# Output projection from split operands, and earlier loads of the first branch tiles

### Which function is being tuned?

```python
proj = rms_norm(x, norm1) @ w_in     # q/k/v, decays, attention q/k/v, gates
o_a = delta_rule(...)                # gated DeltaNet branch, (T, 512)
o_b = attention(...)                 # dilated window branch, (T, 256)
merged = sigmoid(gate_a) * (o_a @ w_br_a) + sigmoid(gate_b) * (o_b @ w_br_b)
x = x + merged @ w_out               # (1024 x 1024): the output projection
h2 = rms_norm(x, norm2)
x = x + square(relu(h2 @ w_up)) @ w_down
y = rms_norm(x, final_norm)
```

### What was edited?

Each `out` product is now a wide one of the weight's high half with the high and low halves of `mg` side by side (264 columns), and a narrow one of the weight's low half with the high half of `mg` (132 columns). The two halves of the bank are added on VectorE, so emptying has two additions. ScalarE copies each `out` tile to `oH`; VectorE subtracts for `oL`, and for tiles 1, 4 and 7 GpSimd does. `oH` and `oL` have two buffers each. The merged activations are split per tile into `mgS` by ScalarE and VectorE. The loads of branch tiles 0 to 3 are issued among those of the last gate tiles, and `xo` after the second `out` tile.

```diff
+OUT_LOW_ON_POOL = (1, 4, 7)
+def out_low(i):
+    on_pool = i in OUT_LOW_ON_POOL
+    return "o_low_p" if on_pool else "o_low_v", sum(1 for x in range(i + 1) if (x in OUT_LOW_ON_POOL) == on_pool)
@@ make_order, last part of a job
+            if kind == "br_a" and i:
+                order.append(("mgsplit", i - 1))
+            if kind == "br_a" and i >= KD - SPLIT:
+                order.append(("osplit", i - KD + SPLIT))
             order.append(("empty", j))
+            if kind == "br_b" and i == KD - 1:
+                order.append(("mgsplit", i))
+            if kind == "out" and i + SPLIT < KD:
+                order.append(("osplit", i + SPLIT))
@@
+LATE_RING_FREE = next(JOBS[ev[1]][3][0] for ev in ORDER[ORDER.index(("pt_s", 1)):] if ev[0] == "part" and ev[2] == 0)
@@ load_tile
+                elif OUT <= before < UP:
+                    name, n = out_low(before - OUT)
+                    sp.wait_ge(sem(name), n)
@@ program_sync
-            for w in range(Q0 + RAW, OUT):
+            for w in range(Q0 + RAW, BR):
                 load_tile(sp, w)
+                if 0 <= w - LATE_RING_FREE - RAW < RAW:
+                    load_tile(sp, BR + w - LATE_RING_FREE - RAW)
...
-            sp.wait_ge(sem("s_made"), NU)
-            sp.dma_start(xo[:], a["xo"]).then_inc(sem("xo_in"), 16)
-            for w in range(OUT, NTILE):
+            for w in range(BR + RAW, NTILE):
                 load_tile(sp, w)
+                if w == OUT + 1:
+                    sp.wait_ge(sem("s_made"), NU)
+                    sp.dma_start(xo[:], a["xo"]).then_inc(sem("xo_in"), 16)
@@ dense_part
+                if kind == "out":
+                    pe.wait_ge(sem(out_low(i)[0]), out_low(i)[1])
+            if kind == "out" and i == 0:
+                pe.wait_ge(sem("mg_low"), k + 1)
-                elif kind == "out":
-                    pe.wait_ge(sem("mg_made"), KD)
+            elif kind == "out":
+                PE.matmul(bank[:, 0:2 * OWN], oH[:, i % SPLIT, k], mgS[:, k], start=(k == 0), stop=False)
+                ins = PE.matmul(bank[:, 0:OWN], oL[:, i % SPLIT, k], mgS[:, k, 0], start=False, stop=(k == KD - 1))
@@ ScalarE
+                elif ev[0] == "mgsplit":
+                    act.wait_ge(sem("mg_made"), ev[1] + 1)
+                    A.activation(mgS[:, ev[1], 0], mg[:, ev[1]], ACT.Copy).then_inc(sem("mg_high"), 1)
+                elif ev[0] == "osplit":
+                    i = ev[1]
+                    name, n = raw_in(OUT + i)
+                    act.wait_ge(sem(name), n)
+                    if i == 0:
+                        act.wait_ge(sem("pvs_done"), 1)
+                    if i >= SPLIT:
+                        act.wait_ge(sem("seg_done"), TILE_SEG[OUT + i - SPLIT])
+                    A.activation(oH[:, i % SPLIT], raw_tile(OUT + i), ACT.Copy).then_inc(sem("o_high"), 1)
@@ VectorE, empty of out
-                V.tensor_tensor(x1[:, m], bank, xo[:, m], ALU.add).then_inc(sem("emptied_v"), 1)
+                own_v.link(dve, V.tensor_tensor(x1[:, m], bank, xo[:, m], ALU.add))
+                V.tensor_tensor(x1[:, m], dense[JOB_BANK[j]][:, OWN:2 * OWN], x1[:, m], ALU.add).then_inc(sem("emptied_v"), 1)
@@ VectorE
+                elif ev[0] == "mgsplit":
+                    dve.wait_ge(sem("mg_high"), ev[1] + 1)
+                    V.tensor_tensor(mgS[:, ev[1], 1], mg[:, ev[1]], mgS[:, ev[1], 0].bitcast(F32), ALU.subtract).then_inc(sem("mg_low"), 1)
+                elif ev[0] == "osplit" and ev[1] not in OUT_LOW_ON_POOL:
+                    dve.wait_ge(sem("o_high"), ev[1] + 1)
+                    V.tensor_tensor(oL[:, ev[1] % SPLIT], raw_tile(OUT + ev[1]), oH[:, ev[1] % SPLIT].bitcast(F32), ALU.subtract).then_inc(sem("o_low_v"), 1)
@@ GpSimd
+                elif ev[0] == "osplit" and ev[1] in OUT_LOW_ON_POOL:
+                    pool.wait_ge(sem("o_high"), ev[1] + 1)
+                    G.tensor_tensor(oL[:, ev[1] % SPLIT], raw_tile(OUT + ev[1]), oH[:, ev[1] % SPLIT].bitcast(F32), ALU.subtract).then_inc(sem("o_low_p"), 1)
```

More of the change, by code:

```diff
@@ L570, in build @@
         sc = ExitStack()
+        oH, oL = sb("oH", [P, SPLIT, KD, P], F32R, sc), sb("oL", [P, SPLIT, KD, P], F32R, sc)
+        sc.close()
+        sc = ExitStack()
         uu = sb("uu", [P, DFF // P, OWN], F32, sc)
@@ L615, in build @@
         prod = tc[:].rearrange("p n j -> p (n j)")
+        sc = ExitStack()
+        mgS = sb("mgS", [P, KD, 2, OWN], F32R, sc)
+        sc.close()
         amat = sb("amat", [P, NU - 1, NH, P])
@@ L815, in dense_part @@
                 kk = k - ks[0] + KD * tiles.index(w)
-                x = {"br_a": osq, "br_b": ob, "out": mg, "up": h2, "down": uu}.get(kind)
+                x = {"br_a": osq, "br_b": ob, "up": h2, "down": uu}.get(kind)
                 x = hown[:, kk, 0 if kind == "q" else PREV:OWNP] if x is None else x[:, kk]
```

### Where does the old version spend its time?

One profiled execution on the slowest core, in us unless ns is written; L12 is line 12 of the kernel. 1 busy time (PEld: TensorE's weight loads), 2 busy tenths in 40 slices (PEclk: granted clock), 3 DMA queues, 4 the chain that ended last, 5 costly groups with the idle time before them and its releaser, 6 DMA issues.

```text
span 585.3 us, 10274 instructions; the slowest of 8 cores (579.2 to 585.3 us)
## 1 busy us (share of the span) xinstructions
PE 542.7 (93%) x4321; PEld 501.3 (86%) x4321; DVE 274.8 (47%) x575; ACT 179.9 (31%) x421; POOL 71.4 (12%) x53
## 2 busy tenths in 40 slices
PE   0999999999969999888989998999998999999996
PEld 0689999999959989775678776799998999999995
DVE  1976757979799960155666764200122211100001
ACT  4933254242332123234353435032510311100001
POOL 0105114532233011100011000000000100000000
PEclk9999999999979999996799998699898999999999
DMA  8961351121124030595000000055499998888870
GB/s 191 272 151 54 60 178 38 39 71 36 37 73 139 7 139 10 171 217 151 1 2 2 1 1 19 19 181 180 139 284 329 317 300 293 292 275 288 291 253 37
DMA packets 28137, 81.06 MB, mean 138 GB/s; under 512 B 5212, under 2 KB 9868, under 8 KB 27916
## 3 DMA queue, kind: packets, MB, share of 16 engines
q1 hardware_dynamic: 25720, 77.71, 43.7%
q10 hardware_dynamic: 2372, 2.70, 2.0%
HBM read 78.44 MB, written 3.26 MB: 140 GB/s over the span
## 4 chain that ended last, share of the span: by engine, by line
PE 81%; DVE 7%; ACT 4%; DMA 4%; issue 2%; POOL 1%; SPq 0%; DVEq 0%; ACTq 0%
PE dense L819 30%; PE dense L812 22%; PE dense L802 9%; PE work L1034 3%; PE dense L1018 2%; DMA wR_late<-in_wbig 2%; DMA rows<-in_x 2%; PE dense L949 2%; PE dense L938 2%; PE dense L944 1%; DVE blk_a L1379 1%; PE work L838 1%; PE dense L1025 1%; DVE wL L755 1%; POOL wL L751 1%
## 5 line engine op out<-in xcount | busy, mean ns | idle before, releaser
L812 PE MATMUL dense<-hH,wH 128*128 128x342 f32 (+3 forms) x288 | 94.3, 328 | 5.8 <-DVE kT L1500 5.8
L812 PE MATMUL dense<-hL,wH 128*128 128x342 f32 (+3 forms) x288 | 92.6, 321 | 0.0
L812 PE MATMUL dense<-hH,wL 128*128 128x342 f32 (+3 forms) x288 | 92.5, 321 | 0.0
L819 PE MATMUL dense<-hown,wR 128*128 128x132 f32 (+1 forms) x480 | 64.0, 291 | 0.2
L819 PEld LDWEIGHTS dense<-hown,wR 128*128 128x128 f32 x480 | 60.4, 202 | 2.0 <-issue 1.4
L812 PEld LDWEIGHTS dense<-hH,wH 128*128 128x128 f32 x288 | 55.9, 194 | 7.2 <-DVE kT L1500 6.1
L812 PEld LDWEIGHTS dense<-hL,wH 128*128 128x128 f32 x288 | 55.8, 194 | 0.2
L812 PEld LDWEIGHTS dense<-hH,wL 128*128 128x128 f32 x288 | 55.7, 193 | 0.0
L751 POOL TENSOR_TENSOR wL<-wR,wH 128x1024 fp32r<-128x1024 f32 x16 | 38.2, 2392 | 135.9 <-ACT wH L747 135.9
L802 PE MATMUL dense<-wH,hH 128*128 128x256 f32 (+1 forms) x144 | 40.6, 282 | 2.6 <-DVE wL L755 2.4
L802 PE MATMUL dense<-wL,hH 128*128 128x256 f32 (+1 forms) x144 | 40.3, 280 | 0.0
(11 more groups left out here) (270 smaller groups left out, 926.2 us busy)
## 6 DMA issues: line engine op xcount, KB each, us to landing
wR<-in_wbig SPq DMA_DIRECT2D x86, 512.0 KB, 5.0
wR_late<-in_wbig SPq DMA_DIRECT2D x36, 512.0 KB, 5.4
rows<-in_x SPq DMA_DIRECT2D x4, 684.0 KB, 14.8
growb<-grow_d ACTq DMA_DIRECT2D x1, 1536.0 KB, 13.0
wR_late<-in_wbr SPq DMA_DIRECT2D x4, 384.0 KB, 8.1
wR<-in_wbr SPq DMA_DIRECT2D x4, 384.0 KB, 10.2
rows<-in_x SPq DMA_DIRECT2D x2, 688.0 KB, 9.3
out_win<-in_cw SPq DMA_DIRECT2D x2, 512.0 KB
```

The lines of the kernel that those rows point to most:

```text
L812: ins = PE.matmul(bank[0:m, 0:hi - lo], x, y[:, k, lo:hi], start=(k == 0 and t == 0), stop=(k == KD - 1 and t == len(terms) - 1))
L819: ins = PE.matmul(bank[:, 0:n], raw_tile(w)[:, k], x, start=(p == 0), stop=(p == len(parts) - 1))
```

### How long did it take before?

| what | value |
|---|---|
| time, 3 runs | 588.23 us median, 587.79 lowest, 613.4 highest |
| the profiled execution | 587.13 us, span 585.3 us on the slowest core (579.2 to 585.3) |
| busy, share of the span | PE 93%, PEld 86%, DVE 47%, ACT 31%, POOL 12% |
| chain that ended last, by engine | PE 81%, DVE 7%, ACT 4%, DMA 4% |
| 443 to 446 us | PE busy 0.82 of 3.00 us, granted clock 1.00, DMA share 0.98 |
| 446 to 448 us | PE busy 1.82 of 2.00 us, granted clock 0.51, DMA share 1.00 |
| 448 to 450 us | PE busy 2.00 of 2.00 us, granted clock 0.64, DMA share 0.94 |
| 450 to 462 us | PE busy 12.00 of 12.00 us, granted clock 1.00, DMA share 1.00 |

### What did the forecast say?

The weight-splitting engines were taken to become the limit in the output projection, ending it at 472 to 475 us against 462.4: 10 to 13 us more, perhaps 1 for the next stage, giving 601 us, range 595 to 607.

### Faster or slower?

Run time went up by 3.8%.

The changed kernel takes 611.75 us (median of 4 runs) against 589.3 us before: 1.038 times as long, 95% interval 1.034 to 1.042, about 22 us slower. The profiled execution took 612.38 us, with spans of 601.2 to 610.6 us against 579.2 to 585.3 before. In some executions the cores of one die (0 to 3 or 4 to 7) are granted a lower clock than the others and take longer; the ratio above leaves these out, and on one chip of the experiments, where cores 0 to 3 were so nearly always, cores 4 to 7 are compared as well.

A forecast was written before the change was run, and what follows sets the result against it.

The forecast's parts named there:

- the weight splits stand in one line with the emptying of the banks: Output projection: ScalarE empties tile i before copying tile i+2, VectorE then subtracts, so the weight engines become the limit; 10 to 13 us more.
- a cycle by way of VectorE: Output projection: addition, square and copy h, emptying, weight copy and subtraction take 0.6 + 0.6 + 1.05 + 1.25, about 3.5 us.
- 24 to 27 was forecast: Output tiles 0 to 7: VectorE cycles 10.6, GpSimd's part 9.4, hops 0.6, exposed products 3.3 to about 6 us.
- the change removes the DMA wait by the earlier branch loads: Start of the output projection: the 2.36 us wait for the first weight tile goes, as branch tiles load earlier.
- some 18.6 us from the last branch product's end to the last output product: Output projection before the change: from about 443.8 us to about 462.4 us, taken as the baseline.
- Output tile 0 ends near 448 us: Start of the output projection: splitting tile 0 among the branches delays the last merged halves, so tile 0 ends near 448 us.
- Perhaps 1 us more for a slow start of the next stage: MLP after the output projection: its 115 us stay, with perhaps 1 us more for a slow start.
- 1.5 to 1.9 us a tile: Output projection: assumed pace of the wide and narrow products at full pace, as no row had the narrow shape.
- the 1.84 of the forecast: Output projection before the change: us a tile at full pace, from four tiles in 7.36 us.

### Why was the prediction wrong?

The direction and the main mechanism were right: 601 us (595 to 607) and a slowdown were forecast, 611.75 was measured. Of some 10 us that it fell short, one effect was left out altogether and two terms were mis-sized.

**The main cause of the slowdown, forecast in kind: the weight splits stand in one line with the emptying of the banks, and TensorE waits for them.** The stretch from the last branch product to the first MLP product took 33.6 us on the median core, against 15.8 before. With the weight splits left out, the new products kept and the loads in the old order it took 16.7 us, and on cores 4 to 7 the kernel was as fast as before (592.1 against 591.7 us, median span). With the copies of ScalarE merely moved ahead of its emptying it took 25.2 us, against 32.6 in the changed kernel on the same chip, and the kernel 618.0 instead of 627.4 us (8.0 us less on cores 4 to 7). On core 6, the slowest, TensorE's own time grew by 18.4 us (34.3 against 15.9): 8.9 us more waiting (10.1 against 1.2), and 9.5 us more of products, some 0.6 by their new form and the rest by a lower clock. The two are not two causes side by side. Where a tile of products took 3.7 us at half the clock, the line of splits took 3.5 us a tile too, so a faster TensorE would mostly have waited. An estimate of what the clock added to that line, from the same core's timeline: 0.4 us (an addition that waited for products), 1.1 and 1.7 us (tiles 4 and 7, which TensorE waited for and then took 3.2 and 3.7 us over, against 2.05 at full clock), some 3 us.

**The step that a cycle by way of VectorE (empty a tile, copy the next but one, subtract) is about 3.5 us, longer than a tile's products, held.** The copies of ScalarE started 3.5, 3.9, 2.9, 5.1 and 3.4 us apart; the 2.9 and 5.1 belong to the tile that GpSimd subtracts, and the 3.9 holds the 0.4 us above. From the end of tile 0 to the end of tile 7 it took 27.3 us where 24 to 27 was forecast, 24 at full clock and 27 with TensorE's clock falling in the pauses. The upper end is the right one: the granted clock was 0.50 from 460 to 465 us and 0.66 to 0.68 to 475 us.

**The step that failed outright: "the change removes the DMA wait by the earlier branch loads".** It did remove the wait of the first output tile, but it made others among the gates, which the forecast had at zero. The 384 KB loads were issued alternately with the 512 KB loads of the last gate tiles. The waits in the changed kernel, slowest core:

```profile
428.42 2.04 PE L855 MATMUL dense<-hown,wR 128*128 128x132 f32 x16 [0.89 <-DMA wR<-in_wbig]
...
431.67 2.04 PE L855 MATMUL dense<-hown,wR 128*128 128x132 f32 x16 [1.22 <-DMA wR<-in_wbig]
...
435.30 2.04 PE L855 MATMUL dense<-hown,wR 128*128 128x132 f32 x16 [1.59 <-DMA wR<-in_wbig]
```

The last gates took 24.9 instead of 20.6 us on the median core, 4.3 us more. The sum was there to be done: in those microseconds a gate tile and a branch tile, 896 KB, were issued per 1.8 us of products, about 500 GB/s, and in the kernel before no core moved more than 355 GB/s in any 5 us between 415 and 435 us. The moved loads alone, in the kernel before, cost 1.0051 times the time (1.0029 to 1.0073), about 3 us, with the last gates at 25.7 us.

**The baseline, some 18.6 us from the last branch product's end to the last output product, was core 0's number only.** Core 0 waited 2.36 us for the first output tile and then ran at a halved clock. The other seven waited 0.8 to 1.3 us and lost no clock; core 6 waited 1.2 us and ran its first four tiles in 7.44 us, where core 0 took 9.03. The baseline was 15.8 us on the median core, so the forecast began 2.8 us too high. On core 0 itself the stage grew by 15.5 us, on the median by 17.8.

**"Output tile 0 ends near 448 us", 4.2 us after the last branch product, was mis-sized: it ended 6.6 us after.** The forecast had the split of tile 0 in the way of the last merged halves. The split of tile 1 stood there too. VectorE had to make the last low half of the merged activations while GpSimd subtracted for tile 1:

```profile
455.73 2.34 POOL L1785 TENSOR_TENSOR oL<-wR_late,oH 128x1024 fp32r<-128x1024 f32 x1 [126.80 <-ACT oH L1401]
...
456.14 2.08 DVE L1682 TENSOR_TENSOR mgS<-mg,mgS 128x132 fp32r<-128x132 f32 x1 [0.38 <-ACT mgS L1392]
```

The same instruction took 0.29 to 0.30 us for the seven tiles before. It starts 0.41 us after GpSimd's subtraction and ends 0.15 us after it: VectorE was held up until GpSimd was done. By the Trainium skill, SBUF — State Buffer, section "SBUF: two separate sides", VectorE and GpSimd share a pair of SBUF ports as an exclusive lock: between a VectorE instruction with two SBUF inputs and a GpSimd instruction that reads SBUF, whichever starts first keeps the pair to its end and the other blocks fully. The trace agrees, with 2.08 us in place of 0.29. But the lock is not what the delay hangs on: with all subtractions on VectorE the last low half took 0.30 us, and TensorE waited 2.2 to 2.6 us for it all the same (2.5 in the changed kernel), as VectorE's own subtraction for tile 1 came first. The place of tile 1's split in the order is the cause.

**"Perhaps 1 us more for a slow start of the next stage" was right.** The MLP took 124.0 us against 122.9, and on core 6 the granted clock was 0.61 from 485 to 490 us.

**That the products would not be cheaper was left open (1.5 to 1.9 us a tile) and is settled.** Without splits a tile took 1.88 us from start to start at full clock, against 1.80 before; the 1.84 of the forecast, four tiles in 7.36 us, holds the tail of the last product. The f32 product and the pair of wide and narrow ones have the same two records and two weight loads a part, and take 0.225 and 0.235 us. By the Trainium skill, TensorE: Matmul & The Clock Gate, section "LDWEIGHTS (loading the stationary operand)", a weight load takes about its number of columns / 1.2 in ns, whatever the contraction dimension; for 128 columns that is an estimate of 107 ns. In the trace the records follow each other 0.1125 us apart before and 0.1175 in the new form, just above it, while a weight load's own record lasts 0.19 us and overlaps the next. That the load is what sets the pace was not tried by itself.

### What carries over to other kernels?

Before splitting operands to make products cheaper, measure the pace of the new products on TensorE with the splits left out: two products a part took 0.225 us here in the old form and 0.235 in the new, so there was nothing to win, and the splits could only cost. Where all engines walk one list of events, write out the cycle of the new work together with what stands before and behind it on each engine; a cycle of 3.5 us against products of less than 1.9 us sets the pace. After the pauses TensorE's clock was lower, which added some 3 us to the line (the estimate above) and made TensorE look busy where it would otherwise have waited. An earlier place in the DMA queue is not free for loads issued between tiles that are wanted at once: add up bytes for the few microseconds in which they are issued, and read the baseline of a stage on all cores, not on the slowest alone.

### What did the hardware show that was not expected?

A short VectorE instruction was stretched from 0.29 to 2.08 us by GpSimd's subtraction. VectorE's additions of a PSUM bank and one SBUF tile were not: one started at 469.26 us, in the middle of GpSimd's 2.36 us, and took 0.29.

It goes the other way too. While VectorE subtracted for 1.23 us (471.50 to 472.73), two of GpSimd's additions of squares took 2.07 us together (471.53 to 473.60), where one took 0.47 alone.

A halved clock does not look idle: TensorE was busy 4.81 of 5.00 us at a granted clock of 0.50, and with 23 records (from 460 to 465 us) did what it does in about half the time at 1.00 (92 records in 10 us from 440 to 450).

On the chips of the experiments a further value stood in the granted clock, 0.81, in dense stretches: core 0 of the kernel with the new products, the old loads and no weight splits had 0.81 from 440 to 448 us, 0.82 to 452 and 1.00 from 452 to 460, while it was busy without a break. Its first two output tiles, from 446.9 to 451.2 us, took 2.18 and 2.14 us from start to start instead of 1.88.
